# Sums over partitions of the adaLN vectors: one moved into attention, four turned into transposes and reductions

## The chip, the cores and the metric

The kernel runs on one core of a Trainium2 chip. The metric is device time in microseconds (us) of one execution. Engines are called by the profile's names: PE (TensorE matmul), PEld (its weight load), DVE (VectorE), ACT (ScalarE), POOL (GpSimd), SP (the queue that issues most transfers).

## The reference, cut to what matters

```python
c_act = silu(c)                                            # one conditioning vector of 1024
for l in range(2):
    mod = c_act @ w_ada[l] + b_ada[l]                      # 6 vectors of 1024 per layer
    sh1, sc1, gt1, sh2, sc2, gt2 = split(mod, 6)
    h = x * (1 + sc1) + sh1
    x = layer_norm(ALPHA * x + (1 + gt1) * hybrid_mixer(h, ...))
    h = x * (1 + sc2) + sh2
    x = layer_norm(ALPHA * x + (1 + gt2) * swiglu(h, ...))
```

x is 512 x 1024, all in float32. `hybrid_mixer` is one input projection, a windowed attention (group A) and a top-k attention (group B) of eight heads each, and an output projection. The change concerns only how `c_act @ w_ada` is summed: the twelve vectors of `mod`, above all the shift sh2 of layer 0 and four vectors of layer 1.

## The kernel before, in words

**Vectors of the conditioning.** The matrix `w_ada` streams in pieces of 128 x 1024, eight for each of the twelve groups that `ADA_ORDER` lists (group 2 is sh2 of layer 0, the "second shift"). DVE multiplies each piece by a column of `silu(c)` and adds it into one of two accumulators `ada_acc[:, 0 or 1, :]` (`ada_group`, and `ada_pieces` in the loop). An accumulator then holds 128 partial sums, one per partition, for each of 1024 columns. PE sums over partitions with eight matmuls against a column of ones, so that the vector comes out as a 128 x 8 tile in one PSUM bank (`reduce_mod`, line 676; `reduce_ada`, line 1152). DVE adds the bias `modb` and stores it in `mod` (`take_mod`, and line 2045). The gates of the residuals go another way and are not touched.

**Group 2.** Its first four pieces are added on DVE into `ada_acc[:, 0, :]`. The other four ("aside", loaded to spare tiles) are scaled by ACT and added by POOL into `aside[0]`, which is the tile `g_row` (line 587). `reduce_mod(2, 2)` therefore runs 16 matmuls, a pair of `ada_acc` (L683) and `g_row` (L686) for each of eight columns of bank 2. It stands in the main program of PE between the second step of `project_qb` and `transpose_keys(l, 3, t)`, ahead of `attention`. DVE takes the result at the end of its part ahead of attention, `take_mod(2, 2)`, and PE's first user of bank 2 after it waits on `mod_taken` in `wait_bank2`.

**Attention.** There are 64 heads per layer (8 units of 8, `UNITS`). All engines run one loop over i; at step i PE issues the scores of head i (L990), the transposes of the probabilities of head i-3 (L1001), the values of head i-5 (L1023), and at fixed steps other work, such as the projection of the group-B queries (`project_qb`, steps up to 31, bank 5). DVE masks the scores (L1782), runs rounds of top-k (L1735, L1743), divides by the sums (L1815) and splits the output (L1832). ACT takes exponentials (L1400) and copies (L1409). Each waits for the others by semaphores. Head i may not start on PE before the mask of head i-2 is done; from head 40 (`QB_FREE`), where bank 5 joins the ring of score banks, it is head i-3.

**POOL.** In its stretch ahead of attention POOL clears `kT`, issues fetches of `ada_w` (L486), ropes the A queries (`rope(l, 2, t)`, L423 to L429) and the A keys (`rope_keys`).

**Gate and up loop.** In layer 0, first feed-forward group, PE runs a loop whose turn is four products of 24 matmuls of 512 columns, in banks 4 to 7. Four turns end with `reduce_ada(i)`, which sums groups 5 to 8 (shifts and scales of layer 1) into bank 3, one in each turn. DVE's turn (`feed`) is: four pieces of the accumulation, one low half of a weight (L2007), the product of gate and up (L2033, waits for PE's second product), another low half, the low half of that product (L2038), then the same again for PE's fourth product, and at the end the bias of the reduced vector (L2045).

In the trace the eight sums of a group are 16 PE instructions (rows marked x16), while eight transposes are 8.

## Time and profile before

| | |
|---|---|
| runs, median of 3 | 1274.57 us (1274.48 to 1274.73) |
| profiled execution, its own time | 1274.34 us |
| its span, first to last instruction | 1272.7 us |
| what lies around the span | 1.64 us |
| PE busy | 1235.9 us of the span (97%) |
| DVE, ACT, POOL busy | 802.0, 514.5, 280.7 us |
| mean granted TensorE clock | 0.999 |

The profiled execution is 0.23 us below the median, so a difference worked out in its span can be carried over to the median. PE's busy share includes matmuls that overlap each other; what a stage costs is read from the start of one instruction to the start of the next. In a timeline row, "x16" counts instructions, and the brackets at the end give the engine's idle time before the row and what ended it.

### The profile page before, as it was taken

The numbers are of one execution on the slowest core, as the hardware profiler recorded it, in microseconds if no ns is written. First come the engines' busy times: TensorE is split into PE (matmuls) and PEld (weight loads), VectorE is DVE, ScalarE is ACT, GpSimd is POOL, SyncE is SP. The second block draws the span as 40 slices with busy tenths as digits, with TensorE's granted clock in tenths as the row PEclk, the third lists the DMA queues.
The fourth block names the chain that finished last, engine by engine and source line by source line (L and its number), as shares of the span: only waits on it lengthen the run. The fifth ranks groups of instructions, "written<-read, shape, count | busy, mean of one in ns | idle before, by whom it ended". The sixth has DMA issues, their size and how long they took to land. (4 is left out here: it accounts for less than half of the span.)

```text
span 1272.7 us, 18384 instructions
## 1 busy us (share of the span) xinstructions
PE 1235.9 (97%) x6410; PEld 1032.9 (81%) x6410; DVE 802.0 (63%) x1396; ACT 514.5 (40%) x1031; POOL 280.7 (22%) x284
## 2 busy tenths in 40 slices
PE   6999999999999999999999999999999999999997
PEld 5778887889888888888888688778988888888886
DVE  6899887777777864333776699756733355333338
ACT  3655568254332222222245566862543321222220
POOL 4237237601111010000007367670000000000000
PEclk9999999999999999999999999999999999999999
DMA  9872001434778554322523220112233334322211
GB/s 358 307 265 83 18 11 58 145 109 154 272 273 267 200 165 167 99 92 91 179 85 115 66 67 1 44 59 82 81 118 99 99 99 132 100 98 89 95 65 66
DMA packets 44850, 158.30 MB, mean 124 GB/s; under 512 B 5872, under 2 KB 5872, under 8 KB 44784
## 3 DMA queue, kind: packets, MB, share of 16 engines
q1 hardware_dynamic: 30528, 109.07, 25.0%
q0 software_dynamic: 12960, 47.19, 11.2%
q10 hardware_dynamic: 1296, 1.17, 0.3%
q8 instruction: 40, 0.66, 0.2%
q14 instruction: 26, 0.21, 0.1%
HBM read 155.31 MB, written 2.10 MB: 124 GB/s over the span
## 5 line engine op out<-in xcount | busy, mean ns | idle before, releaser
L657 PE MATMUL bank<-hT_hi,w_hi 128*128 128x512 f32 x640 | 249.5, 390 | 0.0
L659 PE MATMUL bank<-hT_hi,w_lo 128*128 128x512 f32 x640 | 249.0, 389 | 0.0
L658 PE MATMUL bank<-hT_lo,w_hi 128*128 128x512 f32 x640 | 249.0, 389 | 0.0
L2007 DVE TENSOR_TENSOR w_lo<-w_raw,w_hi 128x1024 fp32r<-128x1024 f32 x88 | 107.9, 1226 | 147.0 <-ACT w_hi L1472 147.0
L1311 ACT ACTIVATE w_hi<-w_raw 128x1024 fp32r<-128x1024 f32 x96 | 100.7, 1062 | 198.6 <-PE bank L659 186.0
L1472 ACT ACTIVATE w_hi<-w_raw 128x1024 fp32r<-128x1024 f32 x88 | 93.0, 1057 | 161.1 <-PE bank L659 155.7
L657 PE MATMUL bank<-w_hi,hT_hi 128*128 128x512 f32 (+2 forms) x392 | 148.1, 378 | 3.0 <-ACT pq L1349 2.0
L1587 DVE TENSOR_TENSOR w_lo<-w_raw,w_hi 128x1024 fp32r<-128x1024 f32 x88 | 114.4, 1314 | 53.1 <-ACT w_hi L1311 51.7
L659 PE MATMUL bank<-w_hi,hT_lo 128*128 128x512 f32 (+2 forms) x392 | 142.6, 364 | 0.0
L658 PE MATMUL bank<-w_lo,hT_hi 128*128 128x512 f32 (+2 forms) x392 | 142.3, 363 | 0.0
L659 PEld LDWEIGHTS bank<-hT_hi,w_lo 128*128 128x128 f32 x640 | 120.1, 188 | 25.1
L658 PEld LDWEIGHTS bank<-hT_lo,w_hi 128*128 128x128 f32 x640 | 120.2, 188 | 24.8
L657 PEld LDWEIGHTS bank<-hT_hi,w_hi 128*128 128x128 f32 x640 | 120.2, 188 | 24.7
L657 PE MATMUL bank<-w_hi,gu_hi 128*128 128x512 f32 x264 | 102.9, 390 | 0.0
L659 PE MATMUL bank<-w_hi,gu_lo 128*128 128x512 f32 x264 | 102.7, 389 | 0.0
L658 PE MATMUL bank<-w_lo,gu_hi 128*128 128x512 f32 x264 | 102.7, 389 | 0.0
L493 POOL TENSOR_TENSOR rs_out<-rs_in,minus_half 128x1 f32<-128x1 f32 x31 | 21.4, 689 | 366.5 <-DVE rs_in L1857 325.5
L2033 DVE TENSOR_TENSOR gu<-bank,silu_g 128x512 f32<-128x512 f32 x44 | 30.4, 692 | 102.2 <-PE bank L659 101.7
L657 PEld LDWEIGHTS bank<-w_hi,hT_hi 128*128 128x128 f32 x392 | 73.9, 188 | 21.7 <-issue 7.0
L1465 ACT ACTIVATE silu_g<-bank 128x512 f32<-128x512 f32 x44 | 26.3, 598 | 156.2 <-PE bank L659 149.7
L659 PEld LDWEIGHTS bank<-w_hi,hT_lo 128*128 128x128 f32 x392 | 73.9, 188 | 11.5
L658 PEld LDWEIGHTS bank<-w_lo,hT_hi 128*128 128x128 f32 x392 | 74.0, 189 | 9.9 <-issue 0.5
(220 smaller groups left out, 2216.5 us busy)
## 6 DMA issues: line engine op xcount, KB each, us to landing
w_raw<-in_weights SPq DMA_DIRECT2D x184, 512.0 KB, 3.5
ada_w<-in_w_ada POOLq DMA_DIRECT2D x76, 512.0 KB, 5.1
ada_w<-in_w_ada SPq DMA_DIRECT2D x4, 512.0 KB, 6.6
qT<-in_w_ada SPq DMA_DIRECT2D x4, 512.0 KB, 9.9
xs<-in_x SPq DMA_DIRECT2D x4, 512.0 KB, 16.2
g_row<-in_ln_row POOLq DMA_DIRECT2D x4, 512.0 KB, 5.5
b_row<-in_ln_row POOLq DMA_DIRECT2D x4, 512.0 KB, 6.7
trunk_out<-xs SPq DMA_DIRECT2D x8, 256.0 KB, 2.0
```

Of the source, the lines that this page charges most:

```text
L493: nc.gpsimd.tensor_tensor(rs_out[:, n:n + 1], rs_in[:, n:n + 1], minus_half[:], ALU.pow)\
L657: pe.matmul(dst, a_hi, b_hi, start=first, stop=False)
L658: pe.matmul(dst, a_hi, b_lo, start=False, stop=False)
L659: return pe.matmul(dst, a_lo, b_hi, start=False, stop=last)
L1311: nc.scalar.activation(w_hi[:, p % RING, :], w_raw[:, p % RING, :], ACT.Copy).then_inc(hi_ready, 1)
L1465: nc.scalar.activation(silu_g[:, f, :], bank[GU_BANK[g] + 2 * f][:], ACT.Silu)\
L1472: nc.scalar.activation(w_hi[:, s, :], w_raw[:, s, :], ACT.Copy).then_inc(hi_ready, 1)
L1587: nc.vector.tensor_tensor(w_lo[:, p % RING, :], w_raw[:, p % RING, :], w_hi[:, p % RING, :].bitcast(F32), ALU.subtract).then_inc(lo_ready, 1)
L2007: nc.vector.tensor_tensor(w_lo[:, s, :], w_raw[:, s, :], w_hi[:, s, :].bitcast(F32), ALU.subtract).then_inc(lo_ready, 1)
L2033: nc.vector.tensor_tensor(gu[:, f, :], bank[GU_BANK[g] + 2 * f + 1][:], silu_g[:, f, :], ALU.mult).then_inc(gu_ready, 1)
```

## The change

- POOL adds `aside[0]` into `ada_acc[:, 0, :]` (128 x 1024) ahead of its first `rope(0, 2, 0)`, so group 2 has one accumulator. It no longer waits for `mod_reduced` ahead of `ln_rows(1)`.
- `reduce_mod(2)` has eight matmuls instead of sixteen. PE runs it at step 36 of attention, into bank 5, after a wait for the last evacuation of bank 5. DVE's `take_mod` stands at step 38, ahead of the mask of head 38. Head 40, the first to use bank 5 for scores, waits for it.
- `reduce_ada` in the loop has eight transposes of 128 x 128 into banks 2 and 3. DVE sums each bank over its innermost 128 columns with a TENSOR_REDUCE into a new tile `mod_sum`, and adds the bias from there.
- `mod_sum` takes 8 of the 32 floats of a spare tile, so no other tile moves.

```diff
@@ -63,6 +63,7 @@
 QB_BANK = 5
 
 QB_FREE = 40
+REDUCE_AT = 36
 PAIRS_FROM = 48
 PT_RING = 4
 DVE_HEADS = (3, 7)
@@ -144,6 +145,7 @@
         cc = sb("cc", [P, 2, KD])
         modb = sb("modb", [P, 6 * DEPTH, KD])
         mod = sb("mod", [P, 6 * DEPTH, KD])
+        mod_sum = sb("mod_sum", [P, KD])
         lnc = sb("lnc", [P, 2 * DEPTH, 2, KD])
         hcoef = sb("hcoef", [P, 2 * DEPTH, 2, KD])
         gcol = sb("gcol", [P, DEPTH, 2, 4])
@@ -160,7 +162,7 @@
         recip = sb("recip", [P, 2, HEADS])
         top8 = sb("top8", [P, T, 8])
         exp_first = sb("exp_first", [P, 1])
-        sb("ahead_of_shared", [P, 32])
+        sb("ahead_of_shared", [P, 24])
 
 
         with ExitStack() as att:
@@ -271,6 +273,7 @@
         aside_summed = sem("aside_summed")
         ada_summed = sem("ada_summed")
         mod_taken = sem("mod_taken")
+        mod_summed = sem("mod_summed")
         mod_reduced = sem("mod_reduced")
         gate_in = [sem("gate_in0"), sem("gate_in1")]
         gt_spread = sem("gt_spread")
@@ -603,6 +606,10 @@
                     pool.wait_ge(small_in, 16 * 4)
                 if l == 0:
                     ada_fetch(4 * KD + RING)
+                    pool.wait_ge(ada_used, ASIDE[0])
+                    nc.gpsimd.tensor_tensor(ada_acc[:, 0, :], ada_acc[:, 0, :], aside[0], ALU.add)\
+                        .then_inc(aside_summed, 1)
+                    pool.wait_ge(aside_summed, 4)
                 for t in range(T):
                     rope(l, 2, t)
                 for t in range(T):
@@ -623,7 +630,6 @@
                         gained_low_half(l, WO_AT.index(i))
                 if l == 0:
                     ada_fetch(5 * KD + RING)
-                    pool.wait_ge(mod_reduced, 3)
                 ln_rows(2 * l + 1)
                 for t in range(T):
                     rsqrt(l, 8 + t)
@@ -678,13 +684,10 @@
 
                 pe.wait_ge(ada_used, ring_place((g + 1) * KD))
                 if g == 2:
-                    pe.wait_ge(aside_summed, 3)
+                    pe.wait_ge(aside_summed, 4)
                 for k in range(KD):
                     m = pe.matmul(bank[b][:, k:k + 1], ada_acc[:, g % 2, k * P:(k + 1) * P], ones[:, 0:1],
-                                  start=True, stop=g != 2)
-                    if g == 2:
-                        m = pe.matmul(bank[b][:, k:k + 1], aside[0][:, k * P:(k + 1) * P], ones[:, 0:1],
-                                      start=False, stop=True)
+                                  start=True, stop=True)
                 m.then_inc(mod_reduced, 1)
 
             def first_mod(g, vector, first):
@@ -909,9 +912,6 @@
                     pe.wait_ge(qk_ready, at_chunk(l, 4, n))
                 else:
                     pe.wait_ge(proj_evac, at_evac(l, 3, T - 1))
-                    if l == 0:
-
-                        pe.wait_ge(mod_taken, 3)
 
             def transpose_q(l, c, t, before=None):
 
@@ -982,6 +982,9 @@
                     pe.wait_ge(masked, at_head(l, u, h) - (2 if n < QB_FREE else 3))
                 if n == QB_FREE:
                     pe.wait_ge(proj_evac, at_evac(l, 4, T - 1))
+                    if l == 0:
+
+                        pe.wait_ge(mod_taken, 3)
                 if kind == "B" and h == 0:
                     pe.wait_ge(qk_ready, at_chunk(l, 4, t))
                 if n == 0:
@@ -1078,6 +1081,10 @@
             def attention(l):
                 in_bank2 = ("chunk", 3)
                 for i in range(64 + LAG_Y):
+                    if i == REDUCE_AT and l == 0:
+
+                        pe.wait_ge(proj_evac, at_evac(l, 4, T - 1))
+                        reduce_mod(2, QB_BANK)
                     if i < PAIRS_FROM:
                         head_scores(l, i // 8, i % 8)
                     elif i < 64 and i % 2 == 0:
@@ -1153,8 +1160,8 @@
 
                     pe.wait_ge(ada_used, i * KD + ring_place(5 * KD))
                     for k in range(KD):
-                        m = pe.matmul(bank[3][:, k:k + 1], ada_acc[:, 1, k * P:(k + 1) * P], ones[:, 0:1],
-                                      start=True, stop=True)
+                        m = pe.transpose(bank[2 + k // 4][:, k % 4 * P:(k % 4 + 1) * P],
+                                         ada_acc[:, 1, k * P:(k + 1) * P], ident[:])
                     m.then_inc(mod_reduced, 1)
 
                 if g == 0:
@@ -1252,10 +1259,6 @@
                     transpose_q(l, 2, t)
                 for j in range(2):
                     project_qb(l, 0, j)
-                if l == 0:
-
-                    pe.wait_ge(proj_evac, at_evac(l, 3, 2))
-                    reduce_mod(2, 2)
                 for t in range(T):
                     transpose_keys(l, 3, t)
                 project_qb(l, 0, 2)
@@ -1970,6 +1973,8 @@
                 for i in range(64 + LAG_SPLIT):
                     for t in ROUND_TILES.get(i, ()):
                         top_max(t)
+                    if i == REDUCE_AT + 2 and l == 0:
+                        take_mod(2, QB_BANK)
                     if i < 64:
                         u, h = i // 8, i % 8
                         mask_scores(l, u, h)
@@ -2042,8 +2047,12 @@
                         if with_ada and i1 == 5:
 
                             dve.wait_ge(mod_reduced, i + 4)
-                            nc.vector.tensor_tensor(mod[:, bass.ds(i + 4, 1), :],
-                                                    bank[3][:, 0:KD].unsqueeze(1),
+                            for half in range(2):
+                                nc.vector.tensor_reduce(mod_sum[:, 4 * half:4 * half + 4],
+                                                        bank[2 + half][:].rearrange("p (k s) -> p k s", k=4),
+                                                        mybir.AxisListType.X, ALU.add).then_inc(mod_summed, 1)
+                            dve.wait_ge(mod_summed, i * 2)
+                            nc.vector.tensor_tensor(mod[:, bass.ds(i + 4, 1), :], mod_sum[:].unsqueeze(1),
                                                     modb[:, bass.ds(i + 4, 1), :], ALU.add).then_inc(mod_taken, 1)
                 if with_ada:
                     dve.wait_ge(mod_taken, ADA_COLUMNS)
@@ -2105,8 +2114,6 @@
                 convert(l, C0P[4] + 3)
                 top_rounds(0, EARLY_ROUNDS)
                 convert(l, C0P[4] + 4)
-                if l == 0:
-                    take_mod(2, 2)
                 attention(l)
                 residual(l, WO0, WO0_ORDER[1], True)
                 if l == 0:
```

PE ahead of attention of layer 0, at the place where the sums stood. Before, the last pair of the sixteen matmuls and what follows (`pk` holds the A keys):

```order
L683 MATMUL bank<-ones,ada_acc 128x1
L686 MATMUL bank<-ones,g_row 128x1
L942 MATMUL bank<-ident,pk 128x128 [waits proj_evac,keys_roped]
L942 MATMUL bank<-ident,pk 128x128 [waits keys_roped] x3
L657 MATMUL bank<-w_hi,hT_hi 128x512 [waits lo_ready,hi_ready]
```

With the change, the last two products of `project_qb` and the same transposes:

```order
L664 MATMUL bank<-w_lo,hT_hi 128x512
L665 MATMUL bank<-w_hi,hT_lo 128x512
L942 MATMUL bank<-ident,pk 128x128 [waits proj_evac,keys_roped]
L942 MATMUL bank<-ident,pk 128x128 [waits keys_roped] x3
L663 MATMUL bank<-w_hi,hT_hi 128x512 [waits lo_ready,hi_ready]
```

The transposes of the keys follow the projection with nothing between them.

PE in attention of layer 0, at the border of steps 35 and 36. Before (`pq` here holds probabilities, `pT` their transposes; L990 is the scores of head 36):

```order
L1023 MATMUL bank<-v_a,pT 128x128 [waits pT_act]
L1023 MATMUL bank<-v_a,pT 128x128
L990 MATMUL bank<-kT,qT 128x128 [waits masked]
L1001 MATMUL bank<-ident,pq 128x128 [waits pT_act,probs]
L1023 MATMUL bank<-v_a,pT 128x64 [waits pT_act]
```

With the change:

```order
L1026 MATMUL bank<-v_a,pT 128x128 [waits pT_act]
L1026 MATMUL bank<-v_a,pT 128x128
L689 MATMUL bank<-ones,ada_acc 128x1 [waits aside_summed,ada_used,proj_evac]
L689 MATMUL bank<-ones,ada_acc 128x1 x7
L993 MATMUL bank<-kT,qT 128x128 [waits masked]
L1004 MATMUL bank<-ident,pq 128x128 [waits pT_act,probs]
L1026 MATMUL bank<-v_a,pT 128x64 [waits pT_act]
```

The eight sums stand ahead of the scores of head 36, which are now L993.

DVE in the loop, from the end of a turn to its branch. Before:

```order
L2038 TENSOR_TENSOR gu_lo<-gu,gu_hi 128x512
L2044 REGISTER_ALU [waits gu_lo_ready]
L2045 ISA [waits mod_reduced]
L2045 TENSOR_TENSOR mod<-bank,modb 128x8
L2025 REGISTER_ALU
L2025 COMPARE_AND_BRANCH
```

With the change:

```order
L2043 TENSOR_TENSOR gu_lo<-gu,gu_hi 128x512
L2049 REGISTER_ALU [waits gu_lo_ready]
L2051 TENSOR_REDUCE mod_sum<-bank 128x4 [waits mod_reduced]
L2051 TENSOR_REDUCE mod_sum<-bank 128x4
L2055 ISA [waits mod_summed]
L2055 TENSOR_TENSOR mod<-mod_sum,modb 128x8
L2030 REGISTER_ALU
L2030 COMPARE_AND_BRANCH
L2030 UNCONDITIONAL_BRANCH
```

Two reductions are added, and the addition of the bias now waits for them instead of for PE.

## Rows read from the trace of the kernel before

**Rows 1.** The page: busy time of the engines, and TensorE's granted clock by fortieth.

```profile
PE 1235.9 (97%) x6410; PEld 1032.9 (81%) x6410; DVE 802.0 (63%) x1396; ACT 514.5 (40%) x1031; POOL 280.7 (22%) x284
...
PEclk9999999999999999999999999999999999999999
```

**Rows 2.** Waits of PE from 240 to 650 us (engine, line, cause: total, times, longest).

```profile
PE bank L1117 <- ACT hT_hi L1334: 0.2, 1, 0.2
```

**Rows 3.** Timeline of PE ahead of attention (start us, us, what, count of instructions).

```profile
124.91 0.28 PE L683 MATMUL bank<-ones,ada_acc 128*128 128x1 f32 x2
128.17 0.36 PE L686 MATMUL bank<-ones,g_row 128*128 128x1 f32 x2
128.39 0.64 PE L942 MATMUL bank<-ident,pk 128*128 128x128 f32 x4
130.39 0.71 PE L990 MATMUL bank<-kT,qT 128*128 128x128 f32 x4
```

**Rows 4.** Timelines of POOL, ACT and DVE at the same place (idle before in brackets).

```profile
124.41 0.47 POOL L429 TENSOR_TENSOR pk<-gt_row 128x128 f32<-128x128 f32 x1
...
125.25 0.20 ACT L1535 ACTIVATE exp_first<-ident 128x1 f32<-128x1 f32 x1
...
129.12 1.21 ACT L1387 ACTIVATE kT<-bank 64x512 f32<-64x512 f32 x2 [3.67 <-PE bank L942]
...
128.57 0.17 DVE L1645 TENSOR_TENSOR mod<-bank,modb 128x8 f32<-128x8 f32 x1 [1.66 <-PE bank L686]
...
130.91 0.35 DVE L1782 CUSTOM_DVE_ANT_0 pq<-bank,band,nsink 128x128 f32<-128x128 f32 x1 [1.72 <-PE bank L990]
```

**Rows 5.** Timeline of PE around head 36 of layer 0.

```profile
185.59 0.39 PE L990 MATMUL bank<-kT,qT 128*128 128x128 f32 x2
...
190.65 0.30 PE L1001 MATMUL bank<-ident,pq 128*128 128x128 f32 x1 [0.80 <-ACT pT L1409]
```

**Rows 6.** Timeline of DVE in the same stretch.

```profile
185.23 0.29 DVE L1782 CUSTOM_DVE_ANT_0 pq<-bank,band 128x128 f32<-128x128 f32 x1 [0.73 <-PE bank L990]
...
187.19 0.28 DVE L1782 CUSTOM_DVE_ANT_0 pq<-bank,band 128x128 f32<-128x128 f32 x1
...
190.37 0.15 DVE L1824 TENSOR_SCALAR rs_in<-mean_sq 128x1 f32<-128x1 f32 x1 [0.58 <-ACT bank L1419]
```

**Rows 7.** Timeline of POOL from the additions of the aside tiles to the key ropes.

```profile
60.66 2.50 POOL L587 TENSOR_TENSOR g_row<-g_row,scores 128x1024 f32<-128x1024 f32 x1 [0.31 <-ACT scores L1369]
...
96.36 1.29 POOL L423 TENSOR_TENSOR scratch<-pq,sin_t 128x512 f32<-128x512 f32 x1 [5.59 <-ACT pq L1349]
...
116.80 0.57 POOL L423 TENSOR_TENSOR gt_row<-pk,sin_t 128x128 f32<-128x128 f32 x1 [3.10 <-ACT v_a L1364]
```

**Rows 8.** Timeline of DVE beside an addition on POOL, and where the new one falls.

```profile
58.38 2.51 DVE L429 TENSOR_TENSOR pq<-scratch 128x512 f32<-128x512 f32 x1
...
93.00 1.23 DVE L1587 TENSOR_TENSOR w_lo<-w_raw,w_hi 128x1024 fp32r<-128x1024 f32 x1
```

**Rows 9.** Timeline of PE: the loop's sums over partitions, and eight transposes in layer 1.

```profile
330.33 1.84 PE L1156 MATMUL bank<-ones,ada_acc 128*128 128x1 f32 x16
332.03 0.49 PE L657 MATMUL bank<-hT_hi,w_hi 128*128 128x512 f32 x1
...
887.51 1.03 PE L673 MATMUL bank<-ident,xs 128*128 128x128 f32 x8
888.30 0.47 PE L657 MATMUL bank<-w_hi,hT_hi 128*128 128x512 f32 x1
```

**Rows 10.** Timeline of DVE over one turn of the gate and up loop.

```profile
333.69 0.17 DVE L2045 TENSOR_TENSOR mod<-bank,modb 128x8 f32 x1 [0.24 <-DVE gu_lo L2038]
...
343.35 0.69 DVE L2033 TENSOR_TENSOR gu<-bank,silu_g 128x512 f32<-128x512 f32 x1 [2.73 <-PE bank L659]
...
354.23 0.69 DVE L2033 TENSOR_TENSOR gu<-bank,silu_g 128x512 f32<-128x512 f32 x1 [1.46 <-PE bank L659]
```

**Rows 11.** Busy time over the loop (PE, PEld, DVE, ACT, POOL, clock, DMA share, GB/s).

```profile
300.00:410.00 110.00, 110.00 (x552) 93.60 (x551) 81.27 (x80) 39.04 (x47) 18.59 (x35) 1.00 0.76 253
```

## The prediction

> **What bounds the kernel now.** I read the page first. PE is busy for 97% of the span, its clock stands in the top tenth in all 40 slices, and no other engine passes 63% [rows 1]. So the question at each place of the change is whether PE is waited for there. The list of waits says so for the long stretch from the end of attention to the end of layer 0: between 240 and 650 us PE waited 0.2 us in all [rows 2]. What PE issues less in there comes off the end, as long as nobody else becomes late. In attention that can't be assumed, because PE, ACT and DVE wait for each other in turn; there I read the timelines of the engines side by side.
>
> **Part 1: the sums ahead of attention go.** The sixteen matmuls start at 124.91 and the key transposes at 128.39, so they hold PE's queue for 3.48 us [rows 3]. Is anybody else the bound there? DVE waits 1.66 us for these very sums, and then 1.72 us more for the scores of head 0, which stand behind them on PE [rows 4]. ACT waits 3.67 us for the transposed keys. So PE is what is waited for, and everything shifts forward, if the inputs of the shifted steps are there. The last rope of the keys ends at 124.88 on POOL; its transpose is the last of four and would start at 124.91 + 3 x 0.11 = 125.24 (0.11 is an estimate: four transposes in 0.4 us). ACT's table load for the exponential and its first use end at 125.45; the copies of the keys would start at 129.12 - 3.48 = 125.64. Both fit, by 0.4 and 0.2 us. Taken: **-3.48 us**. The bounds are that and, if a late input held it back, about -1.3 (rival B).
>
> **Part 2: eight sums at head 36.** Half of the instructions cost half: eight sums of the same kind in the loop take 332.03 - 330.33 = 1.70 us from start to start [rows 9]. They stand ahead of the scores of head 36, which started at 185.59 [rows 5]. Their wait for bank 5 is for ACT's step 32, four steps back, so I cost it at nothing. How much of the 1.70 is on the path? Where DVE waits for scores, its mask starts 0.52 us after PE starts the head: 130.39 to 130.91 for head 0 [rows 3, 4]. The mask of head 36 started only at 187.19 [rows 6], 1.6 us after its scores, because DVE first had to split an output tile that ACT delivered late. With the sums in front it could start at 185.59 + 1.70 + 0.52 = 187.81, so DVE is delayed by 187.81 - 187.19 = 0.62 us. PE itself had 0.80 us of idle at 190.65, waiting for ACT [rows 5], and shorter ones before it, so its own delay shrinks to that of DVE and ACT. DVE's new addition of the bias at step 38 costs 0.17 us [rows 4] and a short wait for itself of 0.24 us, as a DVE instruction behind its own semaphore shows in the loop [rows 10]. It is covered by the 0.58 us that DVE waits for ACT at 190.37, right behind the mask that it delays [rows 6]. Head 40 now waits for that addition, that is for DVE's step 38 where it waited for step 37. Behind head 40 in PE's queue is the transpose that waited 0.80 us for ACT anyway, which covers it. If these covers are gone, the price is the full 1.70 + 0.17 + 0.24 = 2.11 us. Bounds 0 and +2.11; taken **+0.62 us**, nearer to the lower one because the slack is read in place.
>
> **Part 3: POOL's addition.** A like one, 128 x 1024, took 2.50 us [rows 7]. POOL is idle for 5.59 us ahead of its first rope at 96.36, that is from 90.77, and everything that the addition waits for is older. It would run from 90.8 to 93.3, 3 us ahead of that rope. Even a later one would find 3.10 us of idle ahead of the key ropes at 116.80. On POOL it costs nothing. Beside it, DVE pays: an operation of DVE on two SBUF tiles took 2.51 us while POOL was adding [rows 8], where one of the same size from PSUM takes 0.69 [rows 10]. DVE's low half at 93.00 would meet the last 0.3 us of POOL's addition. The sums of the index scores before it read PSUM. Bounds 0 and +0.5; taken **+0.15 us**, since DVE's next step starts with some slack. By the Trainium skill, SBUF — State Buffer, section "SBUF: two separate sides", the pair of ports shared by VectorE and GpSimd is an exclusive lock, held for a whole instruction, and a VectorE operation with two SBUF inputs fully blocks behind a GpSimd one. By that rule a collision from its very start would cost the low half up to 2.5 us instead of my 0.3; the trace agrees that it can (2.51 us above), but the place says that only the tail collides.
>
> **Part 4: the loop.** Each of four turns loses 1.70 us of sums on PE and gains eight transposes. Eight transposes in a stream of the same matmuls took 888.30 - 887.51 = 0.79 us from start to start [rows 9]. That is 0.91 us per turn, 4 x 0.91 = **-3.64 us** on an engine that waits for nobody. DVE gains two reductions of 128 x 512 from PSUM. No such instruction is in the trace. The nearest row is the product of gate and up, which reads as many elements from PSUM in 0.69 us [rows 10]; the longest for 512 elements a partition is the 2.51 us of rows 8, beside an arithmetic instruction of POOL, and in the loop POOL only issues transfers. I take 0.69 each and one more short wait of 0.24: 1.6 us per turn. DVE's waits for PE in a turn are 2.73 + 1.46 = 4.19 us [rows 10], and PE's shorter turn takes 0.91 of the first. 2.73 - 0.91 - 1.6 = 0.2 us is left there and 1.46 behind it, so DVE stays covered, though barely at its first wait. The transfers ran at a share of 0.76 over the loop [rows 11] and have 0.9 us less in each turn.
>
> [...]
>
> **Sum.** -3.48 + 0.62 + 0.15 - 3.64 = -6.35 us. The profiled execution took 1274.34 us, so 1268.0; the median of the runs shown is 0.23 higher, 1274.57, so **1268.2 us**.
>
> **The rivals.**
> - A: head 36 gets all of the new work, because ACT and DVE have as little slack there as PE. For it: a step earlier, at 185.23, DVE did wait for PE, 0.73 us [rows 6]. Against: the mask of head 36 didn't. Time: 2.11 - 0.62 = 1.5 more than forecast, 1269.7.
> - B: PE arrives at the keys, and POOL or ACT is late. For it: the margins are 0.4 and 0.2 us. Against: both follow earlier PE work that doesn't move. If POOL's 2.50 us came into the chain, less its margin of 0.36, 2.1 of 3.48 us would be lost: 1270.3.
> - C: transposes pass at their own duration. Single ones last 0.30 us [rows 5] and 0.27 would make 2.2 us for eight: 4 x (2.2 - 1.70) = +2.0 in place of -3.64, so 1274.57 - 2.71 + 2.0 = 1273.9. Against it are rows 9.
> - D: the loop gives nothing back, since transfers pace it: 1274.57 - 2.71 = 1271.9. Against: PE doesn't wait in it [rows 2].
> - E, the slower side: the two reductions make DVE the bound of the loop. A turn has 4.19 - 0.91 = 3.28 us for 2R + 0.24, so DVE decides from R = 1.5 us on. At R = 3 us, DVE is 2.96 us late per turn, and the loop loses 4 x (2.96 - 0.91) = 8.2 us: 1274.57 - 2.71 + 8.2 = 1280.1. For it is only that nothing like it is in the trace; against, that PSUM reads of 512 elements take 0.69.
>
> **How the numbers follow.** Forecast 0.70, A 0.14, B 0.05, C 0.03, D 0.04, E 0.04. Downwards the bound is a free head 36 and no collision: 1274.57 - 3.48 - 3.64 = 1267.4, and 0.6 lower if a wait that I don't see also goes. Upwards it takes in A and B with the collision at its worst. Range 1266.8 to 1270.8. About 0.2%, 2.5 us, is what a measurement of this kernel can tell from no change. Faster by more: forecast, A, B and part of D, 0.91; the same: C and the rest of D, 0.06; slower: E, 0.03.
>
> **What would show it.** PE's key transposes start right behind the projection, near 125, and head 0 near 127. The eight sums take 1.7 us near 182 to 184; the mask of head 36 comes some 2.9 us earlier than before, and the end of attention too. In the loop, PE's eight transposes take 0.8 us, each turn shrinks by 0.9 us, and DVE still waits for PE before its product of gate and up. DVE's waits at that line gone would mean E; a mask of head 36 only 1.4 us earlier than before would mean A; idle time of PE ahead of the key transposes, B.

## The result, and the profile after

The changed kernel takes **1268.14 us** (median of 6 runs, 1267.28 to 1269.21), the kernel before 1274.78 (6 runs beside them). The ratio is 0.9944, 95% interval 0.9932 to 0.9956: faster by 0.56%. The prediction was 1268.2 us, range 1266.8 to 1270.8, 0.91 on faster. The profiled execution of the changed kernel took 1268.82 us, its span 1267.1.

The page of the changed kernel, answering to [rows 1]:

```profile
PE 1230.2 (97%) x6362; PEld 1028.0 (81%) x6362; DVE 805.6 (64%) x1404; ACT 514.9 (41%) x1031; POOL 282.9 (22%) x285
...
PEclk9999999999999999999999999999999999999999
```

PE has 48 instructions fewer: 16 of the second shift, and 8 in each of four turns. DVE has the eight reductions more. The clock row still stands in the top tenth everywhere, with transposes in the loop; a digit there stands for 32 us, and one short fall near the start hides in it (below).

To see where time went, I cut the span at four starts that every kernel has: the sixteen query transposes ahead of attention (PE, 120.28 in the kernel before), the scores of head 0, the spreading of the gate right after attention, and the end. Each number is a difference of two starts in the same profile (for the end, of the span and a start).

| profile | transposes to head 0 | head 0 to the gate | gate to the end | transposes to the end |
|---|---|---|---|---|
| before | 10.11 | 103.38 | 1038.93 | 1152.42 |
| changed | 6.57 | 103.62 | 1035.20 | 1145.39 |
| difference | -3.54 | +0.24 | -3.73 | -7.03 |

The span is known to a tenth, so the last two columns are good to about 0.1 us, here and below. From the gate to the first scores of layer 1, which avoids the end, it is 515.88 and 512.12, -3.76.

Ahead of the first mark the two profiles differ by another +1.43 us (120.28 and 121.71), which makes the spans' difference of 5.6. That part is not the change. PE waited 2.90 us for the second tile of x at the start, where it waited 0.82 us before, and its granted clock stood at 0.50 from 32.3 to 35.8, where it was 1.00 before. First that row, then the windows of the changed kernel and of the kernel before (us; PE, PEld, DVE, ACT, POOL busy; granted clock, DMA share, GB/s):

```profile
32.45 1.94 PE L679 MATMUL bank<-ident,xs 128*128 128x128 f32 x8 [2.90 <-issue]
...
32.00:36.00 4.00, 3.55 (x13) 3.25 (x14) 3.80 (x7) 2.70 (x7) 0.00 (x0) 0.57 1.03 408
...
32.00:36.00 4.00, 3.03 (x12) 2.22 (x13) 3.88 (x7) 3.99 (x7) 0.09 (x1) 1.00 1.02 407
```

This lies 60 us ahead of the first instruction that the change touches, and in the fourteen profiles of this case, before and changed among them, the first mark stands anywhere between 119.84 and 122.97. It goes with the clock: in the six profiles where the clock fell near 33 us the mark stands at 121.01 to 122.97, in the eight where it did not at 119.84 to 120.55. The length of the wait alone does not order them: two profiles with a wait of 1.4 us fell, two with 2.2 and 2.4 us did not. What makes the difference stays open. So a single execution says little about one microsecond, and I compare the parts above.

**Ahead of attention.** PE's timeline, answering to [rows 3]; then the ACT and DVE rows that answer to [rows 4]:

```profile
126.09 0.39 PE L665 MATMUL bank<-w_hi,hT_lo 128*128 128x512 f32 x1
126.33 0.60 PE L942 MATMUL bank<-ident,pk 128*128 128x128 f32 x4
...
128.28 0.71 PE L993 MATMUL bank<-kT,qT 128*128 128x128 f32 x4
```

```profile
126.68 0.20 ACT L1538 ACTIVATE exp_first<-ident 128x1 f32<-128x1 f32 x1
127.02 1.21 ACT L1390 ACTIVATE kT<-bank 64x512 f32<-64x512 f32 x2
```

```profile
128.81 0.35 DVE L1785 CUSTOM_DVE_ANT_0 pq<-bank,band,nsink 128x128 f32<-128x128 f32 x1 [0.77 <-PE bank L993]
```

The key transposes follow the projection directly. ACT's first use of the exponential ends 0.14 us before it copies the keys, so the margin (I had written 0.2) held, narrowly. DVE still waits for PE.

**Head 36.** PE, DVE and POOL, answering to [rows 5, 6]:

```profile
183.27 1.84 PE L689 MATMUL bank<-ones,ada_acc 128*128 128x1 f32 x16
184.98 0.47 PE L993 MATMUL bank<-kT,qT 128*128 128x128 f32 x2
...
188.03 0.67 PE L993 MATMUL bank<-kT,qT 128*128 128x256 f32 x2 [0.36 <-DVE mod L1648]
```

```profile
182.92 0.29 DVE L1785 CUSTOM_DVE_ANT_0 pq<-bank,band 128x128 f32<-128x128 f32 x1 [0.73 <-PE bank L993]
...
185.49 0.29 DVE L1785 CUSTOM_DVE_ANT_0 pq<-bank,band 128x128 f32<-128x128 f32 x1 [0.53 <-PE bank L993]
...
185.70 0.29 DVE L1763 TENSOR_SCALAR scores<-scores 128x256 f32<-128x256 f32 x1
186.36 0.29 DVE L1785 CUSTOM_DVE_ANT_0 pq<-bank,band 128x128 f32<-128x128 f32 x1 [0.37 <-DVE scores L1763]
```

The sums take 1.71 us to the scores of head 36, and the mask of head 36 (185.49) now does wait for PE. Head 40 shows a new wait of 0.36 us, for the take.

**The loop.** PE and DVE, answering to [rows 9, 10], and PE's waits from the end of attention to the end of layer 0, answering to [rows 2]:

```profile
328.39 1.03 PE L1163 MATMUL bank<-ident,ada_acc 128*128 128x128 f32 x8
329.18 0.48 PE L663 MATMUL bank<-hT_hi,w_hi 128*128 128x512 f32 x1
```

```profile
331.62 1.29 DVE L2051 TENSOR_REDUCE mod_sum<-bank 128x4 f32<-128x512 f32 x2
333.07 0.17 DVE L2055 TENSOR_TENSOR mod<-mod_sum,modb 128x8 f32 x1 [0.15 <-DVE mod_sum L2051]
...
340.45 0.69 DVE L2038 TENSOR_TENSOR gu<-bank,silu_g 128x512 f32<-128x512 f32 x1 [1.11 <-PE bank L665]
...
351.33 0.69 DVE L2038 TENSOR_TENSOR gu<-bank,silu_g 128x512 f32<-128x512 f32 x1 [1.47 <-PE bank L665]
```

```profile
PE bank L1124 <- ACT hT_hi L1337: 0.2, 1, 0.2
```

Eight transposes take 0.79 us where eight sums took 1.70. Both of DVE's waits for PE are still there, and PE waits for nobody.

### The profile page after: what moved, and what is told of

The parts are those of the page before. It is cut to its first block and busy times, and to the rows that moved or that the text cites. A ratio compares the mean times of both kernels' runs of the same rounds, so it can differ in the third digit from the quotient of the medians.

```text
span 1267.1 us, 18297 instructions
## 1 busy us (share of the span) xinstructions
PE 1230.2 (97%) x6362; PEld 1028.0 (81%) x6362; DVE 805.6 (64%) x1404; ACT 514.9 (41%) x1031; POOL 282.9 (22%) x285
## 5 line engine op out<-in xcount | busy, mean ns | idle before, releaser
L2012 DVE TENSOR_TENSOR w_lo<-w_raw,w_hi 128x1024 fp32r<-128x1024 f32 x88 | 107.8, 1225 | 144.8 <-ACT w_hi L1475 144.8
L2038 DVE TENSOR_TENSOR gu<-bank,silu_g 128x512 f32<-128x512 f32 x44 | 30.4, 692 | 95.8 <-PE bank L665 95.3
```

The lines of the kernel that those rows point to most:

```text
L2012: nc.vector.tensor_tensor(w_lo[:, s, :], w_raw[:, s, :], w_hi[:, s, :].bitcast(F32), ALU.subtract).then_inc(lo_ready, 1)
L2038: nc.vector.tensor_tensor(gu[:, f, :], bank[GU_BANK[g] + 2 * f + 1][:], silu_g[:, f, :], ALU.mult).then_inc(gu_ready, 1)
```

## The experiments

One more view is used below: the start of each head's mask on DVE, counted from the first mask of the same profile, minus the same in the kernel before. It shows at which head attention gains or loses (worked out from the timelines of DVE, us):

| kernel | 13 | 14 to 35 | 36 | 37 | 38 | 39 | 40 | 41 | 44 to 63 |
|---|---|---|---|---|---|---|---|---|---|
| changed | 0.00 | -0.2 | +0.40 | +0.22 | +0.41 | +0.22 | +0.22 | +0.22 | +0.22 |
| sums twice at 36 | 0.00 | -0.2 | +2.20 | +2.51 | +2.70 | +2.51 | +2.51 | +2.51 | +2.5 |
| sums at 34 | -0.05 | -0.25 to 33, then +2.0 and +2.3 | +2.50 | +1.99 | +1.98 | +1.98 | +1.98 | +1.98 | +1.96 |
| sums at 38, take at 40 | -0.01 | -0.2 | -0.24 | -0.24 | -0.24 | -0.24 | +1.50 | +2.09 | +2.6 |
| sums at 38, take at 39 | -0.03 | -0.2 | -0.24 | -0.24 | -0.24 | -0.06 | +0.66 | +1.34 | +1.36 |
| sums at 38, take at 38 | 0.00 | -0.2 | -0.21 | -0.19 | 0.00 | -0.19 | -0.19 | -0.19 | -0.20 |

### Each part alone

The attention part alone (merged accumulator, sums at head 36; the loop as before):

```diff
-                        m = pe.transpose(bank[2 + k // 4][:, k % 4 * P:(k % 4 + 1) * P],
-                                         ada_acc[:, 1, k * P:(k + 1) * P], ident[:])
+                        m = pe.matmul(bank[3][:, k:k + 1], ada_acc[:, 1, k * P:(k + 1) * P], ones[:, 0:1],
+                                      start=True, stop=True)
```

> The attention half of the change alone: POOL's addition, eight sums at head 36, and in the loop the old sums by matmuls. Theory (sum of the prediction): the start gives 3.48 us and head 36 costs 0.2 to 0.6, so 2.9 to 3.3 us faster than before; in its trace the key transposes follow the projection directly and the mask of head 36 starts after its scores with DVE waiting for PE. Rival A (head 36 exposed in full, 2.1 us): 1.4 us faster. Rival B (late keys): 1.4 us faster or less, with PE idle ahead of the key transposes.

Measured: 1270.98 us (7 runs; 0.9967 of before, 0.9956 to 0.9978). Its parts are 6.59, 103.61 and 1039.06: the gains ahead of attention and the loss in it as in the changed kernel, the loop's end as before.

The loop alone (the kernel before with the transposes and reductions, and nothing else of the change):

> The loop half alone: transposes and reductions in the gate and up loop, attention as before. Theory: each turn 0.91 us shorter on PE, 3.6 us faster than before, DVE still waiting for PE before its product of gate and up in every turn. Rival D (something else paces the loop): no change. Rival E (reductions bind): slower, with no wait of DVE for PE left.

Measured: 1271.41 us (6 runs; 0.9971, 0.9959 to 0.9983). Its parts are 10.08, 103.38 and 1035.20: the loop is worth 3.73 us and nothing else moves. The two halves don't act on each other: -3.52 + 0.23 of the one and -3.73 of the other are -7.02, the whole to within the 0.1 us of the spans.

The merge alone (POOL's addition, and eight sums instead of sixteen at their old place; PE's part of the edit, against the changed kernel):

```diff
+                if l == 0:
+                    pe.wait_ge(proj_evac, at_evac(l, 3, 2))
+                    reduce_mod(2, 2)
                 for t in range(T):
                     transpose_keys(l, 3, t)
...
-                    if i == REDUCE_AT and l == 0:
-                        pe.wait_ge(proj_evac, at_evac(l, 4, T - 1))
-                        reduce_mod(2, QB_BANK)
```

> POOL's addition and eight sums instead of sixteen, but at the old place ahead of attention; old loop. Theory (the path goes through PE there, and time on it is instructions times their length): half of 3.48 us, 1.7 to 1.8 us faster than before, so the move to head 36 is worth another 1.2 to 1.5 us. Rival (the addition on POOL slows DVE beside it by 0.5 us or more): 1.2 us faster or less.

Measured: 1272.66 us (11 runs; 0.9981, 0.9972 to 0.999). The parts are 8.33, 103.37 and 1038.89, so the merge gives 1.78 us, half of the start's gain, at no cost anywhere. What the move adds to it is the other half, 1.76 us, less what head 36 costs.

### The place in attention

The sums issued twice at head 36:

```diff
-                for k in range(KD):
+                for k in [k for _ in range(2 if g == 2 else 1) for k in range(KD)]:
```

> The changed kernel with the eight sums at head 36 issued twice, 1.7 us more of PE there. Theory (the first 1.1 us or so hides behind DVE, which is late with the mask of head 36 for another reason, and the rest is on the path): that cover is used up by the first eight, so the second eight cost nearly their length, 1.2 to 1.7 us more than the changed kernel. Rival (PE's idle time in the ten us behind head 36 absorbs whatever is put there): 0 to 0.4 us more.

Measured: 1271.14 us (5 runs; 0.9962, 0.9948 to 0.9976); attention 105.90, 2.28 us more than with one set, though the second set is only 1.70 long. The mask of head 36 is 1.80 us later, which is the set itself with no cover left. The other half microsecond comes after it, with the clock at half: from the scores of head 36 to those of head 37 PE takes 1.00 us where it took 0.81, and from there to the mask of head 37 it is 0.87 us instead of 0.57, with no wait of PE between. PE's timeline and windows (PE, PEld, DVE, ACT, POOL, granted clock, DMA share, GB/s) of this run:

```profile
183.33 3.63 PE L689 MATMUL bank<-ones,ada_acc 128*128 128x1 f32 x32
186.82 0.47 PE L993 MATMUL bank<-kT,qT 128*128 128x128 f32 x2
...
187.82 0.74 PE L993 MATMUL bank<-kT,qT 128*128 128x128 f32 x2
...
188.99 0.63 PE L993 MATMUL bank<-kT,qT 128*128 128x128 f32 x2
```

```profile
186.00:187.00 1.00, 1.00 (x10) 1.00 (x10) 0.00 (x0) 0.00 (x0) 0.62 (x1) 1.00 0.00 0
187.00:188.00 1.00, 1.00 (x8) 1.00 (x8) 0.51 (x3) 0.56 (x3) 0.00 (x0) 0.71 0.51 106
188.00:189.00 1.00, 1.00 (x7) 1.00 (x7) 0.31 (x3) 0.35 (x3) 0.00 (x0) 0.50 0.98 352
```

The sums two heads earlier:

```diff
-REDUCE_AT = 36
+REDUCE_AT = 34
```

> The changed kernel with the eight sums two steps earlier, ahead of the scores of head 34, and VectorE's take two steps earlier. Theory: what hides the sums at head 36 is that VectorE stands back there (its wait for ScalarE's part of the weights, and work beside POOL). Ahead of head 34 the mask of head 35 already waited 0.73 us for TensorE before the change, so VectorE has little left there, and the eight sums (1.69 us) show for 0.7 to 1.7 us more: 1268.8 to 1269.8, attention 104.2 to 105.2 us after head 0's scores where it was 103.62. Rival, the place does not matter since attention takes up 1.7 us anywhere: 1268.1.

Measured: 1269.95 us (6 runs; 0.9964, 0.9952 to 0.9976); attention 105.34, 1.72 more than at 36, a little over the upper end of what I had given. DVE shows it; so does a wait of PE ahead of the sums:

```profile
182.99 0.29 DVE L1785 CUSTOM_DVE_ANT_0 pq<-bank,band 128x128 f32<-128x128 f32 x1 [2.19 <-PE bank L993]
```

```profile
180.67 1.95 PE L689 MATMUL bank<-ones,ada_acc 128*128 128x1 f32 x16 [0.52 <-ACT pq L1352]
```

At 34 nothing else keeps DVE from its mask, so the whole set is exposed, and the wait for bank 5 too, which is long over at 36. The rival, that the place doesn't matter, is out.

The sums two heads later, with the take at step 40:

```diff
-REDUCE_AT = 36
+REDUCE_AT = 38
```

> The changed kernel with the eight sums two steps later, ahead of the scores of head 38, and the take at step 40, just ahead of the mask of head 40, whose scores wait for the take. Theory: the scores of head 40 now start only after the take, so VectorE's mask 40 follows the take by the wait for these scores (about 0.5 to 1 us), beside the eight sums that have 0.6 to 0.8 us of cover there: 1268.4 to 1269.9. Rival, the place does not matter: 1268.1.

Measured: 1269.31 us (5 runs; 0.9954, 0.994 to 0.9968); which is within what I gave, but the first mark of its profile stands as early as 119.85. Attention takes 105.99, 2.37 us more than at 36, and that is outside. But the table of masks doesn't speak of a bad place for the sums: up to head 39 nothing is lost at all. The loss begins at head 40, whose scores wait for the take:

```profile
187.88 1.19 PE L993 MATMUL bank<-kT,qT 128*128 128x256 f32 x2 [2.06 <-DVE mod L1648]
```

```profile
186.00:188.00 2.00, 0.12 (x1) 0.15 (x1) 1.42 (x7) 1.82 (x9) 1.56 (x2) 0.71 0.55 223
188.00:189.00 1.00, 1.00 (x3) 0.71 (x4) 0.00 (x0) 0.16 (x1) 1.00 (x2) 0.50 0.00 0
```

PE stood still for 2.06 us. Within that wait, at 186.8, its granted clock fell to 0.50, and it stayed there until 193.7, longer than the five us that I wrote into the next expectation. The mask of head 40 is 1.74 us later, and the masks up to head 44 lose 1.1 us more while the clock is at half. No run has the wait without the fall, so the shares of the two are read from the trace and not tested.

The same with the take one step earlier, at 39:

```diff
-                    if i == REDUCE_AT + 2 and l == 0:
+                    if i == REDUCE_AT + 1 and l == 0:
```

> The sums ahead of head 38 as in the run before, but VectorE takes them at step 39 rather than 40. With both at 38 and 40, attention took 105.99 us after head 0's scores (103.62 in the changed kernel), TensorE waited 2.06 us for the take ahead of head 40 and its granted clock then stood at 0.50 for some five us. Theory: the take's place is the cause, not the sums' place; with the take one step earlier that wait falls under 1 us, the clock stays at 1.00 and attention is back at 103.5 to 104.3. Rival, the sums' place is the cause: attention stays at 105.5 or more.

Measured: 1268.05 us (5 runs; 0.9943, 0.993 to 0.9957); attention 104.74, between the theory and its rival. The wait got shorter, but stayed above 1 us, and the clock fell again, from 186.5 to 190.0:

```profile
187.10 1.19 PE L993 MATMUL bank<-kT,qT 128*128 128x256 f32 x2 [1.32 <-DVE mod L1648]
```

```profile
188.00:190.00 2.00, 2.00 (x9) 1.62 (x8) 1.08 (x4) 1.18 (x4) 2.00 (x2) 0.51 0.00 0
```

### The loop: how much more DVE can take

Two more reductions in each turn (the edit shown), and six more, written alike:

```diff
+                            for half in [0, 1] * 1:
+                                nc.vector.tensor_reduce(top8[:, 1, 4 * half:4 * half + 4],
+                                                        bank[2 + half][:].rearrange("p (k s) -> p k s", k=4),
+                                                        mybir.AxisListType.X, ALU.add)
```

> The changed kernel with two more reductions in each of the four turns of the gate and up loop (they repeat the two that are there and write into a buffer that nothing reads): eight more instructions at 0.69 us, 1.37 us a turn on VectorE. Theory: the turn is set by TensorE; VectorE waits 1.11 and then 1.47 us in a turn for the banks of the gate and up product, 2.58 us in all, so 1.37 us more goes into those waits and the time stays at 1268.1 (within 0.5 us). Rival, VectorE decides already: 4 x 1.37 = 5.5 us more, 1273.6.

Measured: 1268.03 us (5 runs; 0.994, 0.9926 to 0.9953); gate to the end 1035.16, as without them. DVE is not the bound.

> The same with six more reductions a turn, 6 x 0.69 = 4.12 us on VectorE. Theory: 2.58 us of it go into the two waits and the rest shows, 1.5 us a turn, 6.2 us in all: 1274.3. If only the first wait (1.11 us) could be used, because the second is made anew by TensorE, it is 4 x 3.0 = 12 us: 1280. If VectorE had no say at all, 1268.1.

Measured: 1269.16 us (5 runs; 0.9958, 0.9944 to 0.9971); gate to the end 1035.62, 0.42 more than without them, where I had expected 6.2. DVE did run out of waits, but at far more work than I had given it. The timeline of DVE and PE's waits from 300 to 420 us in this run:

```profile
330.36 3.68 DVE L2051 TENSOR_REDUCE top<-bank 128x4 f32<-128x512 f32 x6
333.96 1.28 DVE L2055 TENSOR_REDUCE mod_sum<-bank 128x4 f32<-128x512 f32 x2
...
340.43 1.22 DVE L2012 TENSOR_TENSOR w_lo<-w_raw,w_hi 128x1024 fp32r<-128x1024 f32 x1
341.57 0.68 DVE L2038 TENSOR_TENSOR gu<-bank,silu_g 128x512 f32<-128x512 f32 x1
342.17 1.21 DVE L2012 TENSOR_TENSOR w_lo<-w_raw,w_hi 128x1024 fp32r<-128x1024 f32 x1
...
348.87 1.28 DVE L2024 SCALAR_TENSOR_TENSOR ada_acc<-ada_w,cc,ada_acc 128x1024 f32<-128x1024 f32 x1 [0.75 <-DMA ada_w<-in_w_ada]
```

```profile
PE bank L1163 <- DVE ada_acc L2024: 0.3, 1, 0.3
```

Six reductions in a row take 3.60 us from start to start (330.36 to 333.96), 0.60 each, not 6 x 0.69. And more than the two waits for PE went: the waits of 0.3 us for ACT ahead of the low halves (L2012) are gone too, since ACT's part is ready by the time a later DVE comes. From one product (L2038) to the next low half it is 342.17 - 341.57 = 0.60 us, where the changed kernel takes 1.00. With two such places the room in a turn is 1.11 + 1.47 + 2 x 0.4 = 3.4 us at least, against 3.60 added. PE waited 0.3 us in all, once, for the piece at 348.87, which itself had waited 0.75 us for a transfer. That turn is the one that grew, from 22.65 to 23.08 us; the two behind it grew by 0.05 and 0.02.

### Versions beyond the change

The one column sum that is still made by matmuls in the stretch that PE bounds (group 4, between attention and the loop), written like those of the loop (PE's part of the edit; DVE gets the two reductions, and PE's wait for the take moves one tile ahead):

```diff
-                    m = pe.matmul(bank[b][:, k:k + 1], ada_acc[:, g % 2, k * P:(k + 1) * P], ones[:, 0:1],
-                                  start=True, stop=True)
+                    if g == 4:
+                        m = pe.transpose(bank[b - 1 + k // 4][:, k % 4 * P:(k % 4 + 1) * P],
+                                         ada_acc[:, 0, k * P:(k + 1) * P], ident[:])
...
```

> The changed kernel with the one column sum that is left as eight matmuls in the stretch that TensorE bounds, between attention and the gate and up loop (1.84 us by its row, 1.70 to the next instruction), written as in the loop: eight transposes (0.79 us) and two reductions, in two banks. Theory: 0.9 us less, as in each turn of the loop, since VectorE waits 2.38 us for TensorE right behind its take there and the reductions (1.4 us) go into that wait: 1267.2, and the time from the end of attention to the end of the program 1034.3 where it was 1035.2. Rival, the coefficients that follow the take come too late for ScalarE and the next tile waits: no gain.

Measured: 1266.41 us (5 runs; 0.9929, 0.9915 to 0.9942); gate to the end 1034.18, 1.02 less than in the changed kernel. DVE's reductions fill the wait that followed the take (first the changed kernel's row with that wait, then this run):

```profile
263.49 0.69 DVE L1845 TENSOR_TENSOR ztmp<-bank,gt_row 128x512 f32<-128x512 f32 x1 [2.38 <-PE bank L732]
...
259.92 1.27 DVE L1652 TENSOR_REDUCE mod_sum<-bank 128x4 f32<-128x512 f32 x2
...
262.00 0.69 DVE L1856 TENSOR_TENSOR ztmp<-bank,gt_row 128x512 f32<-128x512 f32 x1
```

The same with the take of head 36's sums at step 37:

> The run before with the take of the sums of head 36 at step 37 rather than 38. Theory: TensorE's wait of 0.36 us for the take ahead of head 40 goes, but VectorE is the later one there, so attention stays within 0.2 us of 103.6 and the time is the run before's. Rival, that wait is on the path: attention 103.3, 0.3 us less than the run before.

Measured: 1266.2 us (5 runs; 0.9929, 0.9916 to 0.9943); attention 103.59. The 0.36 us that PE waits ahead of head 40 in the changed kernel was not on the path.

Last, the two lessons together: the late column, the sums at 38, and the take right there, ahead of the mask of head 38:

```diff
-REDUCE_AT = 36
+REDUCE_AT = 38
...
-                    if i == REDUCE_AT + 2 and l == 0:
+                    if i == REDUCE_AT and l == 0:
```

> The run with the late column as transposes, but the sums of the second shift stand ahead of head 38 and VectorE takes them at step 38. In both earlier runs with the sums at 38 the masks of heads 36 to 38 came as early as without any sums there (0.24 us earlier than in the kernel before, counted from the first mask), and all of the loss came at head 40, which waited for the take. Theory: the sums cost nothing at 38 and the take costs all; taken at step 38, ahead of that head's mask, TensorE's wait ahead of head 40 is under 0.5 us, the granted clock stays at 1.00, and attention takes 103.1 to 103.4 us after head 0's scores (103.63 at head 36), the time 0.2 to 0.5 us less than the 1266.4 with the sums at 36. Rival, TensorE idles there for over 1 us whatever the take does, because it runs out of masked heads: the clock falls to 0.50 and attention takes 104 or more.

Measured: **1266.08 us** (5 runs, 1265.51 to 1266.72; 0.9931, 0.9917 to 0.9944), the lowest time here, though its runs overlap with those of the two versions before it. In the trace the theory holds: attention 103.20, 0.42 less than with the sums at 36, no wait of PE for the take shown, and the clock at 1.00:

```profile
186.00:188.00 2.00, 1.94 (x13) 1.36 (x12) 1.62 (x9) 1.83 (x9) 1.08 (x2) 1.00 0.63 256
```

The masks from head 39 on stand where they stood ahead of the sums (-0.20): the eight sums cost nothing there.

## Why the prediction was right

**Part 1, -3.48: right, -3.54.** PE was the one waited for, and the two margins (POOL's last rope, ACT's exponential) held. Rival B is out. The merge alone and the attention part alone show that half of it is the smaller number of sums, half the move.

**Part 2, +0.62: the mechanism was right, the term too large; +0.24 in attention as a whole.** The mask of head 36 is delayed by 0.61 us against its neighbour (-0.21 to +0.40), as worked out from the 0.52 us between scores and mask and the slack of 1.6 us. What I had not seen are two small gains. DVE works off 0.18 us of it by head 37: its step right behind the mask (L1763, L1760 before; the rows follow) took 0.81 us in the kernel before, beside POOL's rope, and 0.29 us now, when the rope ends at 185.75, as it begins; the mask of head 37 then starts as soon as its scores are there. And 0.2 us go at head 14, between the reciprocal and the division of a finished unit: DVE is idle there for 0.23 us in the kernel before, and for 0.04 in the changed one. The merge alone and the loop alone keep that idle time (their masks stay within 0.04), and every version with the take inside attention is without it, so it goes with the move; I did not find how.

```profile
187.39 0.81 DVE L1760 TENSOR_SCALAR scores<-scores 128x256 f32<-128x256 f32 x1
...
184.48 1.27 POOL L432 TENSOR_TENSOR pq<-scratch 128x512 f32<-128x512 f32 x1
...
150.05 0.69 DVE L1815 TENSOR_TENSOR pk<-bank,recip 128x512 f32<-128x512 f32 x1 [0.23 <-DVE recip L1810]
```

(The first and the last row are of the kernel before, the middle one of the changed kernel.) Rival A, all of it exposed, is what happens at head 34 (+1.72) and with a second set at 36, so it was a true danger, excluded at 36 by the slack that was read there. That the take has cover was right too, but I took it for harmless in general: with the sums at 38, a take one or two steps behind them costs over a microsecond.

**Part 3, +0.15: nothing measurable.** POOL's addition starts at 92.22, 1.43 later than the 90.8 I gave, as everything in that profile. Its last 0.2 us overlap the beginning of a step of DVE that takes 1.29 us instead of 1.23, and DVE's next step comes no later (1.29 us behind the start of this one, 1.34 before). The merge alone confirms it: nothing but the 1.78 us gained.

```profile
92.22 2.41 POOL L610 TENSOR_TENSOR ada_acc<-ada_acc,g_row 128x1024 f32<-128x1024 f32 x1
```

**Part 4, -3.64: right, -3.73.** Eight transposes take 0.79 us, as in [rows 9], and rival C, with each transpose at its own duration, is out. By the Trainium skill, TensorE: Matmul & The Clock Gate, "Part 4: PE-mode transpose", the roughly 275 ns of one are mostly access latency; the trace agrees so far as the eight, each 0.27 us long in the trace, hold the queue for 0.79 us and not for the sum of their times. A pair of reductions takes 1.29 us, where I had estimated 2 x 0.69. What I undersized is DVE's cover. I had 0.2 us left at its first wait; it is 1.11, above all because a wait of 0.58 us for ACT earlier in the turn vanishes for a later DVE, and because the way from the low half of the product to the addition of the bias grew by 1.32 us (0.93 to 2.25), not by 1.6: the old wait of 0.24 us in it is gone. Rival E's threshold of R = 1.5 us was therefore too low; in the run with six more reductions the room is just used up by 3.6 us of further work a turn. Rival D is out: the turn shrank by the full 0.9 us.

The sum of the parts is -7.03 against -6.35, since parts 2 and 3 cost less than I gave them. That the median nevertheless hits the predicted time to 0.1 us is luck: the runs scatter over two microseconds, and the stretch ahead of the first mark, in which profiles differ by up to three, is not in the prediction.

## What to carry to other kernels

Put work of an engine where the engine that it feeds is held up by something else, and read that slack at the very step: two heads earlier the same eight instructions cost 1.7 us more, two heads later nothing, if their result is taken at once. Then look at who waits for the result: with the sums at head 38, the place of the consumer alone decided over 0 to 2.8 us. And when an engine gets more work in a loop, count all its waits as room, not only those for the bound engine, as long as nobody waits for it in turn.

## What the runs showed of the hardware

- Within attention the granted clock of TensorE went to 0.50 in three runs: during waits of 2.06 us and 1.32 us that began 1.4 us after the eight sums, and 0.6 us after the end of sixteen sums in a row, without a wait. In the changed kernel, with eight sums and a wait of 0.36 us, it stays at 1.00 there, as does the kernel before with its sixteen sums ahead of attention. At 0.50 the scores of a head (two of 256 columns) took 1.06 to 1.19 us where they take 0.60.
- A step of VectorE from SBUF to SBUF (128 x 256, L1760 before, L1763 changed) takes 0.29 us in the changed kernel, and 0.81 us in the kernel before and with the sums at 38, where it lies beside the arithmetic of GpSimd. By the Trainium skill, SBUF — State Buffer, "SBUF: two separate sides", the ports that the two share are held for a whole instruction; these rows agree: the long step ends 0.15 us after GpSimd's instruction does, in the kernel before and with the sums at 38.
- Ahead of attention, six of the fourteen profiles have the clock at 0.50 for 3.4 us from 32 to 34 us on, and their first mark comes 0.5 to 3.1 us later than in the other eight.
- A TENSOR_REDUCE of 128 x 512 from PSUM takes 0.69 us, in a row one every 0.60 us.
